# First attention of a two-block layer on one core: scores of pairs 3 to 7 as two full-array float32r products of stacked query parts

## The chip, the core and the metric

The kernel runs on one core of a Trainium2 chip. The metric is device time in microseconds of one execution; three runs of the kernel before gave 1724.00, 1724.09 and 1724.63, median 1724.09.

## What is computed

512 tokens of width 1024 go through a first block (a gated feed-forward layer; a mixer made of sparse attention and retention; a second feed-forward layer) and through a second block with two further attentions. The change touches the sparse attention of the first block, and in it the scores of two of its three branches. With 512 tokens the selected-block branch keeps all 8 blocks and the window branch spans 512, so both are causal softmax attentions of 16 heads of 64, with 2 groups of keys:

```
s_s = jnp.einsum('bghqd,bgqnkd->bghqnk', qc, k_sel) * scale
p_s = _masked_softmax(s_s, mask_s)
o_s = jnp.einsum('bghqnk,bgqnkd->bghqd', p_s, v_sel)
...
s_w = jnp.einsum('bghqd,bgkd->bghqk', qc, kw) * scale
p_w = _masked_softmax(s_w, mask_w)
o_w = jnp.einsum('bghqk,bgkd->bghqd', p_w, vw)
return gc[..., 0:1] * o_c + gc[..., 1:2] * o_s + gc[..., 2:3] * o_w
```

All inputs are float32, and the result is to be near the float32 one.

## The kernel before

All large matrices of the kernel are multiplied in float32r: each operand is split in a high part (a cast to float32r) and a low part (the operand minus its high part), and `mm3` (L1068 to L1072) issues three products with 512 moving columns each. Inside the first attention the products are plain float32 on unsplit tiles instead.

The attention is the loop `for u in range(U0)` on each engine, over 56 units. A head pair `hp` (0 to 7) holds two heads, one in partitions 0 to 63 and one in 64 to 127 of `qT[:, hp, :]`; the keys `kz[:, branch, group, :]` stand in both halves. A unit is one tile `t` of 128 queries of one pair, for one branch or (`BOTH`) for both; it sees `(t+1)*128` keys a branch. In pairs 2 to 7 the six units of a pair are, in this order, called here A to F:

| unit | tile of queries | branches | score columns a head |
|---|---|---|---|
| A | 0 | both | 2 x 128 |
| B | 3 | first | 512 |
| C | 1 | both | 2 x 256 |
| D | 3 | second | 512 |
| E | 2 | first | 384 |
| F | 2 | second | 384 |

Each engine has its own program, and semaphores tie them:

- TensorE (the loop at L1368 on), round u: `scores(u + 2)` (L1307, float32, 64 rows of the array a head, the two heads side by side in different rows; it waits for `p_exp`, since two sets of score banks alternate), then `turn1(u)` (L1319, transposes of the probabilities, head 0 when POOL has weighed them, `p_ready`, head 1 when VectorE has, `p1_ready`; it also waits for the copy of the unit before, `pt_evac`), then `values(u - 1)` (L1345, with 64 columns of the array a head). At the end of a pair come 16 products of the compressed branch (L1355).
- VectorE, round u: `weigh_second(u)` (L2152), at times a result's high or low part (`pair_high` L2142, `pair_low` L2145), then `peaks(u + 2)`: the masked row maxima of head 0 and head 1 (L2113), between them the reciprocals of the sums of unit u + 1 (L2138).
- ScalarE, round u: `exps1(u + 1)` (L818), then `evac1(u)`, which copies the transposes from PSUM to SBUF (L827).
- POOL: `weigh(u)` (L591), head 0's probabilities times reciprocal and gate, after the reciprocals.

An order of units, fixed by hand in `UNITS`, is all that schedules this stretch. Before it stand the projections, behind it the projections for retention.

## Time and profile before

| | |
|---|---|
| median of 3 runs | 1724.09 us |
| the profiled execution | 1723.94 us, of which the span of instructions is 1722.0 us |
| TensorE busy in the span | 98% |
| VectorE, ScalarE, POOL busy | 60%, 37%, 4% |
| granted TensorE clock | 0.998 of 2.4 GHz on average |
| attention of the first block | about 465 to 627 us of the span |

Busy time of an engine counts every stretch in which one of its instructions is under way. Matmuls overlap in the records (the next one begins before the modelled end of the last), so what a matmul costs TensorE is read from the distance of two starts, or from the chain of waits, not from its own duration.

### The profile page before, as it was taken

What the parts mean: (1) busy time and instruction counts of PE and PEld (TensorE: products, weight loads), DVE (VectorE), ACT (ScalarE), POOL (GpSimd) and SP (SyncE); (2) the same over time, 40 slices, a digit from 0 to 9 for tenths busy, and PEclk for the clock granted to TensorE, in tenths of its full rate; (3) what the DMA queues carried; (4) which work ended last, traced back from release to release, by engine and by line L of the source; (5) the groups of instructions that cost most, each with busy time, mean ns of one, the idle gap of its engine ahead of it and who ended that gap; (6) DMA issues with size and microseconds to landing.
All of it is one profiled execution on the core that took longest, in us unless ns stands there. A gap on an engine that the chain in (4) does not pass through costs nothing.

```text
span 1722.0 us, 22517 instructions
## 1 busy us (share of the span) xinstructions
PE 1686.9 (98%) x8985; PEld 1338.6 (78%) x8985; DVE 1027.0 (60%) x1667; ACT 645.1 (37%) x1017; POOL 60.6 (4%) x84
## 2 busy tenths in 40 slices
PE   7999999999999999999999999999999999999899
PEld 6888888787866678768888888888888866677687
DVE  5665444456887756347444457643554587878674
ACT  4222222241257742333222233312222567556830
POOL 0000000000012210000000000000000000002200
PEclk9999999999999999999999999999999999999999
DMA  6655433246300015313333233324332333402322
GB/s 204 207 163 176 133 98 90 74 125 195 94 1 2 2 53 146 96 49 81 104 94 97 89 105 98 91 84 121 89 96 81 101 104 98 132 10 62 92 80 73
DMA packets 235372, 167.61 MB, mean 97 GB/s; under 512 B 10437, under 2 KB 221629, under 8 KB 235141
## 3 DMA queue, kind: packets, MB, share of 16 engines
q1 hardware_dynamic: 232948, 161.98, 32.4%
q10 hardware_dynamic: 2320, 4.20, 0.7%
q8 instruction: 71, 1.16, 0.3%
q14 instruction: 33, 0.26, 0.0%
HBM read 156.31 MB, written 6.30 MB: 94 GB/s over the span
## 4 chain that ended last, share of the span: by engine, by line
PE 87%; DVE 8%; ACT 2%; issue 1%; SPq 1%; DMA 1%; POOL 0%; DVEq 0%; ACTq 0%
PE bank L1070 24%; PE bank L1072 24%; PE bank L1071 24%; PE turned L1319 3%; PE bank L1307 2%; PE bank L1345 2%; PE bank L1492 1%; PE bank L1409 1%; DVE w_lo L1722 1%; DVE Pm L2420 1%; DVE bank L2113 1%; PE bank L1618 1%; PE turned L1398 1%; ACT Pm L1016 1%; PE turned L1128 1%
## 5 line engine op out<-in xcount | busy, mean ns | idle before, releaser
L1070 PE MATMUL bank<-h_hi,w_hi 128*128 128x512 f32 x1200 | 472.6, 394 | 3.0 <-DVE h_lo L1777 1.5
L1071 PE MATMUL bank<-h_lo,w_hi 128*128 128x512 f32 x1200 | 467.3, 389 | 0.0
L1072 PE MATMUL bank<-h_hi,w_lo 128*128 128x512 f32 x1200 | 467.2, 389 | 0.0
L649 ACT ACTIVATE w_hi<-w_raw 128x2048 fp32r<-128x2048 f32 (+3 forms) x134 | 236.8, 1767 | 490.6 <-PE bank L1072 490.0
L1722 DVE TENSOR_TENSOR w_lo<-w_raw,w_hi 128x2048 fp32r<-128x2048 f32 (+3 forms) x133 | 280.0, 2106 | 55.3 <-ACT w_hi L649 52.6
L1070 PEld LDWEIGHTS bank<-h_hi,w_hi 128*128 128x128 f32 x1200 | 225.2, 188 | 60.2 <-issue 11.6
L1072 PEld LDWEIGHTS bank<-h_hi,w_lo 128*128 128x128 f32 x1200 | 225.3, 188 | 47.3
L1071 PEld LDWEIGHTS bank<-h_lo,w_hi 128*128 128x128 f32 x1200 | 225.3, 188 | 46.6 <-issue 0.7
L1070 PE MATMUL bank<-u_hi,w_hi 128*128 128x512 f32 x352 | 137.1, 389 | 0.0
L1071 PE MATMUL bank<-u_lo,w_hi 128*128 128x512 f32 x352 | 137.0, 389 | 0.0
L1072 PE MATMUL bank<-u_hi,w_lo 128*128 128x512 f32 x352 | 136.9, 389 | 0.0
L1728 DVE TENSOR_TENSOR act_f<-bank,rsx 128x512 f32<-128x512 f32 x44 | 30.3, 690 | 164.9 <-PE bank L1072 164.9
L818 ACT ACTIVATE Pm<-bank,mstat 128x512 f32<-128x512 f32 (+3 forms) x176 | 98.4, 569 | 16.1 <-DVE mstat L2113 16.1
L764 ACT ACTIVATE silu<-silu 128x512 f32<-128x512 f32 x44 | 27.8, 632 | 199.5 <-DVE silu L1728 199.5
L1319 PEld LDWEIGHTS turned<-cst,Pm 128*128 128x128 f32 x448 | 48.7, 141 | 51.2 <-DVE Pm L2420 18.5
L827 ACT ACTIVATE PTm<-turned 128x512 f32<-128x512 f32 (+3 forms) x84 | 62.1, 739 | 47.6 <-PE turned L1319 46.7
L2113 DVE CUSTOM_DVE_ANT_0 bank<-bank,mask 128x128 f32<-128x128 f32 (+3 forms) x128 | 61.2, 499 | 27.6 <-PE bank L1307 26.3
L1070 PEld LDWEIGHTS bank<-u_hi,w_hi 128*128 128x128 f32 x352 | 66.1, 188 | 14.6 <-issue 0.8
L1072 PEld LDWEIGHTS bank<-u_hi,w_lo 128*128 128x128 f32 x352 | 66.1, 188 | 13.7
L1071 PEld LDWEIGHTS bank<-u_lo,w_hi 128*128 128x128 f32 x352 | 66.1, 188 | 13.7
L1319 PE MATMUL turned<-cst,Pm 128*128 128x128 f32 x448 | 67.6, 283 | 8.9 <-DVE Pm L2420 5.4
L1978 DVE SCALAR_TENSOR_TENSOR x<-bank,x 128x512 f32<-128x512 f32 x32 | 22.1, 691 | 90.2 <-PE bank L1072 90.2
(425 smaller groups left out, 2359.9 us busy)
## 6 DMA issues: line engine op xcount, KB each, us to landing
w_raw<-in_w_in SPq DMA_DIRECT2D x28, 1024.0 KB, 5.5
w_raw<-in_ffn_w_gate SPq DMA_DIRECT2D x44, 512.0 KB, 4.0
w_raw<-in_ffn_w_up SPq DMA_DIRECT2D x44, 512.0 KB, 5.3
w_raw<-in_ffn_w_down SPq DMA_DIRECT2D x32, 704.0 KB, 4.6
ada_w<-in_ada_w SPq DMA_DIRECT2D x16, 768.0 KB, 6.6
w_raw<-in_w_in SPq DMA_DIRECT2D x19, 512.0 KB, 4.2
w_raw<-in_w_out SPq DMA_DIRECT2D x8, 1024.0 KB, 5.0
w_raw<-in_w_branch_nsa SPq DMA_DIRECT2D x8, 512.0 KB, 5.5
```

The source lines that it names most:

```text
L649: act.activation(w_hi[s % 2][:, 0:n], w_raw[s % 2][:, 0:n], ACT.Copy).then_inc(s_hi, 1)
L818: last = act.activation(Pm[u % 2][:, i, c], score_bank(u)[i][:, c], ACT.Exp, bias=mstat[:, u % 2, 2 + m:3 + m], scale=scale, accum_out=mst ...
L827: act.activation(PTm[u % 2][:, 0:maps, 0:n], turned[:, 0:maps, 0:n], ACT.Copy).then_inc(sem("pt_evac"), 1)
L1070: pe.matmul(o, l[0], r[0], start=first, stop=False)
L1071: pe.matmul(o, l[0], r[1], start=False, stop=False)
L1072: return pe.matmul(o, l[1], r[0], start=False, stop=last)
L1307: ins = pe.matmul(bank[2 * (u % 2) + e][:, span(t, i)], qT[r, hp, t * P:(t + 1) * P], kz[r, b, g, 0:n], start=True, stop=True)
L1319: ins = pe.transpose(bank[4 + i][:, b * P:(b + 1) * P], Pm[u % 2][:, i, b * P:(b + 1) * P], ident)
L1345: ins = pe.matmul(place(e, t), vtok[:, b, c:c + 64], PTm[u % 2][:, e, k * P:(k + 1) * P], start=u in FIRST and k == 0, stop=False)
L1722: dve.tensor_sub(w_lo[s % 2][:, 0:n], w_raw[s % 2][:, 0:n], w_hi[s % 2][:, 0:n]).then_inc(s_lo, 1)
L1728: free(dve.tensor_mul(dst, take()[:, 0:n], rsx[:, 0:n]))
L2113: return dve.tensor_tensor_reduce(s_, s_, add, -scale, 3.0e38, ALU.add, ALU.min, mstat[:, u % 2, m:m + 1])
```

## The change

Pairs 3 to 7 get their queries as stacked float32r tiles. For head e of pair hp, `q_stack[hp][e]` has 128 partitions: the 64 rows of the head hold the high part, and the other 64 rows the low part of the same queries. As the keys stand in both halves of `kz`, one product over all 128 rows with `k_high` gives (high + low query) times high key, and a second one with `k_low`, added in the same bank, gives the rest. A head's scores are so 2 float32r products of full height, and the unit of two heads has 4, in place of 2 float32 products (4 where the unit has both branches) that use half the rows each. Branches of one unit are one product now, also in pair 2, where the products stay float32.

The parts are made inside the loop, by 14 casts on ScalarE (`stack_high`, behind `evac1(u)`) and 14 subtractions on VectorE (`stack_low`, behind `peaks(u + 2)`, one round later): 4 for the keys of the two groups (128 x 512 elements each) and 10 for the queries (64 x 512 each). Those of pair 3 are made in four successive rounds from F of pair 1 to C of pair 2, those of pair 4 from F of pair 2 to C of pair 3, and for pairs 5, 6 and 7 there are two, in the rounds of F and A of the two pairs ahead. `scores` of these pairs waits in addition for `stack_low`. The tiles lie where the attention's result parts `a_hi`, `a_lo` of the same pair go later, and where queries and mask buffers are no longer read; no transfer is added.

```diff
--- before.py
+++ after.py
@@ -442,6 +442,18 @@
         U0 = len(UNITS)
         score_bank = lambda u: bank[2 * (u % 2):2 * (u % 2) + 2] if u < U0 else bank[2 - 2 * (u % 2):4 - 2 * (u % 2)]
         FIRST = [min(u for u in range(U0) if UNITS[u][0] == hp) for hp in range(8)]
+        STACKED = 3
+        q_stack = {hp: [at(f"q_stack{hp}{e}", [P, S], F32R, ARENA + (16 * e + 2 * hp) * KB) for e in range(2)] for hp in range(STACKED, 8)}
+        k_high = [at("k_high0", [P, 2, S], F32R, N0 + 34 * KB), at("k_high1", [P, 2, S], F32R, N0 + 4 * KB)]
+        k_low = [at("k_low0", [P, 2, S], F32R, N0)[:, :, :], at("k_low1", [P, 2, GROUPS, S], F32R, N0 + 24 * KB)[:, :, 1, :]]
+        stack_at, stacked, stack_need = {}, [], {}
+        for hp in range(STACKED, 8):
+            parts = [("k", hp // 4, b) for b in range(2)] if hp in (STACKED, 4) else []
+            parts += [("q", hp, e) for e in range(2)]
+            for i, part_ in enumerate(parts):
+                stack_at[FIRST[hp - 1] - 1 + i] = len(stacked)
+                stacked.append(part_)
+            stack_need[hp] = len(stacked)
         FULL_AT = {COMPRESSED: 0}
         for hp in range(1, 8):
             FULL_AT[max(u for u in range(U0) if UNITS[u][0] == hp)] = hp
@@ -843,11 +855,24 @@
                 act.wait_ge(sem("pt_full"), u + 1)
                 act.activation(pTc[:, t, :, :].rearrange("p j q -> p (j q)"), bank[4][:, :], ACT.Copy).then_inc(sem("pt_evac"), 1)
 
+            def stack_high(i):
+                kind, a, b = stacked[i]
+                if kind == "k":
+                    if a and b == 0:
+                        act.wait_ge(sem("stack_low"), stack_need[STACKED])
+                    ins = act.activation(k_high[a][:, b, :], kz[:, b, a, :], ACT.Copy)
+                else:
+                    own = slice(64 * b, 64 * b + 64)
+                    ins = act.activation(q_stack[a][b][own, :], qT[own, a, :], ACT.Copy)
+                ins.then_inc(sem("stack_high"), 1)
+
             exps1(0)
             for u in range(U0):
                 if u + 1 < U0:
                     exps1(u + 1)
                 evac1(u)
+                if u in stack_at:
+                    stack_high(stack_at[u])
                 if u == 2:
                     act.wait_ge(sem("gelu_in"), 1)
                     act.activation(gl[1][:, :], gl[0][:, :], ACT.Tanh, scale=0.7978845608028654).then_inc(sem("gelu_tanh"), 1)
@@ -1301,11 +1326,20 @@
                     ins.then_inc(sem("s_full"), 1)
                     return
                 n, g = (t + 1) * P, hp // 4
-                for i, b in enumerate(branches(br)):
+                if hp >= STACKED:
+                    k = branches(br)
+                    k = slice(k[0], k[-1] + 1)
+                    pe.wait_ge(sem("stack_low"), stack_need[hp])
                     for e in range(2):
-                        r = slice(64 * e, 64 * e + 64)
-                        ins = pe.matmul(bank[2 * (u % 2) + e][:, span(t, i)], qT[r, hp, t * P:(t + 1) * P], kz[r, b, g, 0:n],
-                                        start=True, stop=True)
+                        o, q = bank[2 * (u % 2) + e][:, 0:widths(u)], q_stack[hp][e][:, t * P:(t + 1) * P]
+                        pe.matmul(o, q, k_high[g][:, k, 0:n], start=True, stop=False)
+                        ins = pe.matmul(o, q, k_low[g][:, k, 0:n], start=False, stop=True)
+                    ins.then_inc(sem("s_full"), 1)
+                    return
+                for e in range(2):
+                    r, k = slice(64 * e, 64 * e + 64), branches(br)
+                    ins = pe.matmul(bank[2 * (u % 2) + e][:, 0:widths(u)], qT[r, hp, t * P:(t + 1) * P], kz[r, k[0]:k[-1] + 1, g, 0:n],
+                                    start=True, stop=True)
                 ins.then_inc(sem("s_full"), 1)
 
             def turn(u, blocks, maps):
@@ -2152,6 +2186,16 @@
                     ins = dve.tensor_scalar(p_, p_, mstat[:, u % 2, 8 * i + 7:8 * i + 8], gates[:, t, g1:g1 + 1], ALU.mult, ALU.mult)
                 tick(ins, "p1_ready")
 
+            def stack_low(i):
+                kind, a, b = stacked[i]
+                dve.wait_ge(sem("stack_high"), i + 1)
+                if kind == "k":
+                    ins = dve.tensor_sub(k_low[a][:, b, :], kz[:, b, a, :], k_high[a][:, b, :])
+                else:
+                    own, other = (slice(64 * e, 64 * e + 64) for e in (b, 1 - b))
+                    ins = dve.tensor_sub(q_stack[a][b][other, :], qT[own, a, :], q_stack[a][b][own, :])
+                tick(ins, "stack_low")
+
             dve.wait_ge(sem("gates_ready"), 4)
             peaks(0)
             peaks(1)
@@ -2181,6 +2225,8 @@
                     pair_low(FULL_AT[u - 4])
                 if u + 2 < U0:
                     peaks(u + 2)
+                if u - 1 in stack_at:
+                    stack_low(stack_at[u - 1])
                 if u == 2:
                     gelu_out()
                 if u == 6:
```

What this does to the order on VectorE, in pair 3, from head 1's maxima of E to the weighing of E. `bank0` to `bank3` are score banks, `Pm` probabilities, `mstat` row statistics. Before:

```order
L2113 ISA bank1,mstat_51<-bank1,mask_100 128x384
L2113 ISA mstat_51 128x1
L2152 TENSOR_SCALAR Pm1_126<-Pm1_126,mstat_51,gates_102 128x512
L2145 TENSOR_TENSOR a_lo_95<-bank6,a_hi_94 128x512
L2113 ISA bank2,mstat_51<-bank2,mask_100 128x384
L2113 ISA mstat_51 128x1
L2138 RECIPROCAL mstat_51<-mstat_51 128x2
L2113 ISA bank3,mstat_51<-bank3,mask_100 128x384
L2113 ISA mstat_51 128x1
L2152 TENSOR_SCALAR Pm0_125<-Pm0_125,mstat_51,gates_102 128x384
```

Now (the lines of the changed kernel are numbered anew):

```order
L2147 ISA bank1,mstat_51<-bank1,mask_100 128x384
L2147 ISA mstat_51 128x1
L2196 TENSOR_TENSOR q_stack40_265<-qT_96,q_stack40_265 64x512
L2186 TENSOR_SCALAR Pm1_126<-Pm1_126,mstat_51,gates_102 128x512
L2179 TENSOR_TENSOR a_lo_95<-bank6,a_hi_94 128x512
L2147 ISA bank2,mstat_51<-bank2,mask_100 128x384
L2147 ISA mstat_51 128x1
L2172 RECIPROCAL mstat_51<-mstat_51 128x2
L2147 ISA bank3,mstat_51<-bank3,mask_100 128x384
L2147 ISA mstat_51 128x1
L2196 TENSOR_TENSOR q_stack41_266<-qT_96,q_stack41_266 64x512
L2186 TENSOR_SCALAR Pm0_125<-Pm0_125,mstat_51,gates_102 128x384
```

Each of the two subtractions stands ahead of the weighing of head 1 that the transposes of units D and E wait for, and the later of them is the last of those that pair 4's first scores wait for.

And on TensorE, where pair 4 begins: the score products of A, and behind them the transposes of E of pair 3. Before:

```order
L1307 MATMUL bank<-kz,qT 128x128 [waits p_exp]
L1307 MATMUL bank<-kz,qT 128x128 x3
L1319 MATMUL turned<-cst,Pm_125 128x128 [waits pt_evac,p_ready]
L1319 MATMUL turned<-cst,Pm_125 128x128 x2
L1319 MATMUL turned<-cst,Pm_125 128x128 [waits p1_ready]
L1319 MATMUL turned<-cst,Pm_125 128x128 x2
L1345 MATMUL bank<-PTm_128,vtok 64x128 [waits pt_evac]
L1345 MATMUL bank<-PTm_128,vtok 64x128 x7
```

Now:

```order
L1335 MATMUL bank<-k_high_274,q_stack_265 128x256 [waits stack_low,p_exp]
L1336 MATMUL bank<-k_low_276,q_stack_265 128x256
L1335 MATMUL bank<-k_high_274,q_stack_266 128x256
L1336 MATMUL bank<-k_low_276,q_stack_266 128x256
L1353 MATMUL turned<-cst,Pm_125 128x128 [waits pt_evac,p_ready]
L1353 MATMUL turned<-cst,Pm_125 128x128 x2
L1353 MATMUL turned<-cst,Pm_125 128x128 [waits p1_ready]
L1353 MATMUL turned<-cst,Pm_125 128x128 x2
L1379 MATMUL bank<-PTm_128,vtok 64x128 [waits pt_evac]
L1379 MATMUL bank<-PTm_128,vtok 64x128 x7
```

Four float32 products of 128 columns have become four float32r products of 256 columns, with one wait more, and every transpose and value product of the round stands behind that wait.

## Rows read from the trace of the kernel before

**Rows 1.** The page: the span, and TensorE's busy time.

```profile
span 1722.0 us, 22517 instructions
...
PE 1686.9 (98%) x8985; PEld 1338.6 (78%) x8985; DVE 1027.0 (60%) x1667; ACT 645.1 (37%) x1017; POOL 60.6 (4%) x84
```

**Rows 2.** Chain of waits, 545 to 600 us: start, us, engine and line.

```profile
by line: PE bank L1307 33.6%; PE turned L1319 32.5%; PE bank L1345 29.8%; PE bank L1355 4.8%
...
561.66 1.06 PE bank L1307 x4
...
564.33 0.84 PE bank L1307 x4
...
567.22 0.85 PE bank L1307 x4
...
570.12 0.65 PE bank L1307 x8
...
572.59 1.06 PE bank L1307 x4
...
578.59 1.06 PE bank L1307 x4
```

**Rows 3.** Two stretches: PE, PEld, DVE, ACT, POOL busy us, clock, DMA.

```profile
560.00:577.00 17.00, 17.00 (x170) 11.87 (x172) 12.56 (x49) 13.59 (x39) 4.96 (x8) 1.00 0.01 2
577.00:594.00 17.00, 17.00 (x172) 11.87 (x172) 12.57 (x49) 13.61 (x39) 4.96 (x8) 1.00 0.01 1
```

**Rows 4.** Timeline, TensorE: float32r, 512 columns, first behind products of 64 columns' width.

```profile
626.75 0.50 PE L1070 MATMUL bank<-h_hi,w_hi 128*128 128x512 f32 x1
627.09 0.40 PE L1071 MATMUL bank<-h_lo,w_hi 128*128 128x512 f32 x1
627.32 0.39 PE L1072 MATMUL bank<-h_hi,w_lo 128*128 128x512 f32 x1
```

**Rows 5.** Timeline, TensorE: float32r, 256 columns, behind products of 64 rows.

```profile
685.94 0.39 PE L1070 MATMUL bank<-w_hi,h_hi 128*128 128x256 f32 x1
686.16 0.28 PE L1071 MATMUL bank<-w_lo,h_hi 128*128 128x256 f32 x1
686.28 0.29 PE L1072 MATMUL bank<-w_hi,h_lo 128*128 128x256 f32 x1
```

**Rows 6.** Narrow timelines: first transpose behind a score product, two places.

```profile
1553.91 0.39 PE L1607 MATMUL bank<-kp_lo,q_rope 128*128 128x512 f32 x1
1554.14 0.29 PE L1319 MATMUL turned<-cst,Pm 128*128 128x128 f32 x1
...
582.04 0.33 PE L1319 MATMUL turned<-cst,Pm 128*128 128x128 f32 x1
```

**Rows 7.** The second attention's own splits of 64 x 512: one line of each engine.

```profile
L982 ACT ACTIVATE q_rope<-qm x4: 616/624/628, 1518.5 to 1543.4; 64x512 fp32r<-64x512 f32 x4
...
L2317 DVE TENSOR_TENSOR q_rope<-qm,q_rope x4: 685/686/686, 1521.1 to 1552.6; 64x512 fp32r<-64x512 f32 x4
```

**Rows 8.** Timeline, VectorE, from the maxima of D on, pair 5.

```profile
579.70 0.70 DVE L2113 CUSTOM_DVE_ANT_0 bank<-bank,mask 128x512 f32<-128x512 f32 x1 [1.26 <-PE bank L1307]
...
580.99 0.93 DVE L2152 TENSOR_SCALAR Pm<-Pm,mstat,gates 128x256 f32<-128x256 f32 x2
...
582.55 0.57 DVE L2113 CUSTOM_DVE_ANT_0 bank<-bank,mask 128x384 f32<-128x384 f32 x1
...
585.16 0.57 DVE L2113 CUSTOM_DVE_ANT_0 bank<-bank,mask 128x384 f32<-128x384 f32 x1
...
586.18 0.59 DVE L2152 TENSOR_SCALAR Pm<-Pm,mstat,gates 128x384 f32<-128x384 f32 x1
587.74 0.30 DVE L2113 CUSTOM_DVE_ANT_0 bank<-bank,mask 128x128 f32<-128x128 f32 x1 [0.97 <-PE bank L1307]
```

**Rows 9.** Timeline, POOL: the weighing of C, same pair.

```profile
580.59 1.19 POOL L591 TENSOR_SCALAR Pm<-Pm,mstat,gates 128x256 f32<-128x256 f32 x2 [2.46 <-DVE mstat L2138]
```

**Rows 10.** Timeline, weight loads of TensorE beside rows 4.

```profile
626.86 0.19 PEld L1071 LDWEIGHTS bank<-h_lo,w_hi 128*128 128x128 f32 x1
```

## The prediction, made before the changed kernel ran

> **What bounds the kernel now.** I began with the page: TensorE is busy for 98% of the span [rows 1], so a change on another engine is paid only where TensorE is made to wait. Then the chain of waits over the stretch in which pairs 3 to 6 run. The reader is to see that it names TensorE alone: scores (L1307) 33.6%, transposes (L1319) 32.5%, values 29.8% and the compressed branch 4.8% make the whole chain [rows 2]. Third the sums of two stretches of 17 us, a pair each (D to D is 578.59 - 561.66 = 16.93 us): TensorE 17.00 of 17, VectorE 12.6, ScalarE 13.6, POOL 5.0, clock 1.00 [rows 2, 3]. So time taken from the scores is time gained, until another engine comes last, and VectorE has 4.4 us of idle time a pair, ScalarE 3.4 us. Last the timelines, for the prices and for where that idle time lies.
>
> **Scores, before.** From the last product before to the first transpose behind, the chain gives 0.65 us for A, 1.06 each for B, C and D, 0.84 for E and 0.85 for F [rows 2]; those shown are D, E, F, A, B and the next D, and the piece of C is as long as B's. A pair is 0.65 + 3 x 1.06 + 1.69 = 5.52 us.
>
> **Scores, after.** Nothing before has just these four products; the nearest rows are float32r products of the same height. With 512 columns, behind products in a narrower mode as the values are, the first costs 627.09 - 626.75 = 0.34 us, the next 0.23 [rows 4], and the last, up to a float32 transpose, 1554.14 - 1553.91 = 0.23 [rows 6]. B, C and D become 0.34 + 3 x 0.23 = 1.03. With 256 columns it is 0.22 and then 0.12 [rows 5], so A is 0.22 + 3 x 0.12 = 0.58. 384 columns I take in the middle, 0.28 and 0.175: E and F are 0.81 each. A pair is 0.58 + 3.09 + 1.62 = 5.29 us, a gain of only 0.23. The reason is in the starts: before, both heads' products ran side by side, so four of them cost hardly more than four columns of float32r work do one behind the other. A second gain lies behind the scores: the first transpose is recorded with 0.33 us after 64-row products and with 0.29 after full-height ones [rows 6], which I read as 0.04 us earlier for the rest, 6 x 0.04 = 0.24 a pair. Together 0.47 us a pair, 2.4 us over five pairs. In pair 2 the joined branches of A halve the count of products at the same columns; between no gain and 0.1 us, I take none. Bounds for the five pairs: 1.2 us if the transposes gain nothing; and if the first product cost no more than the others (0.23 for 0.34, 0.12 for 0.22) a further 6 x 0.1 x 5 = 3 us, so 5.4.
>
> **The splits.** They are priced by the second attention, which does the same with tiles of 64 x 512: 0.62 us on ScalarE, 0.69 us on VectorE [rows 7]. On VectorE the next instruction begins about 0.09 before the end of the last, so one subtraction takes 0.60 us of the queue. There are 14 of each: in pairs 2 and 3 four a pair, in pairs 4, 5 and 6 two, in pair 7 none. Loads, stores and POOL's instructions do not change in number.
>
> ScalarE: one cast stands ahead of the exponentials of B, the next ahead of those of C, and where there are four also ahead of D's and E's. 0.5 to 0.6 us each are 1.1 to 2.3 us a pair, in 3.4 us of idle time [rows 3]. I cost it at nothing by itself: the scores that wait for those exponentials come a round later. Without that cover each would show up to 0.6.
>
> VectorE: I follow the rows of one pair [rows 8].
> - First subtraction, behind the maxima of C: VectorE then waits 1.26 us for the scores of D. Free.
> - Second, ahead of the weighing of C: that starts at 581.59 instead of 580.99 and ends at 582.52. The transposes of C begin at 582.04 [rows 6], and those of head 1, half of 1.0 us later, at 582.5, with faster scores at 582.4. I take 0.2 us of waiting. POOL's half, which ends at 580.59 + 1.19 = 581.78 [rows 9], is in time. Two subtractions then vanish: behind the weighing of E there are 0.97 us of idle time before the maxima of the next A.
> - Third, ahead of the weighing of D: now 1.2 us late, its end comes about 0.25 us behind the point at which head 1's transposes of D want it.
> - Fourth, behind the maxima of F: these ended at 586.18, so it starts at about 587.4 and ends at 588.0. The next A is the first unit of the pair whose parts these are, and its scores wait for all four. A's scores began at 570.12 - 0.07 + 16.93 = 586.98 [rows 2]; with the stalls and gains of this pair they are wanted at about 587.2. TensorE waits 0.8 us, and the transposes and values of the round are queued behind it.
>
> So pairs 4, 5 and 6 lose 0.2 us each, pairs 2 and 3 0.2 + 0.25 + 0.8 = 1.25 each: 0.6 + 2.5 = 3.1 us. The bounds: none, if the slack is a little larger than I read; all 14 subtractions in full, 14 x 0.60 = 8.4.
>
> **The sum**, against the profiled execution: 1723.94 - 2.4 + 3.1 = 1724.6 us. The median of the runs is 0.15 above that execution, so 1724.7.
>
> **A rule weighed against the rows.** While one float32r product runs (it began at 626.75), the weights of the next are already being loaded at 626.86, over the same rows of the array, and the next product starts 0.34 and then 0.23 us on, not a load of 0.19 after the end of the last [rows 4, 10]. The Trainium skill, page "TensorE: Matmul & The Clock Gate", section "The mechanism" in Part 3, says that a weight load overlaps with running matmuls only where the row groups differ. By that rule giving up the two halves exposes four loads a unit. The rows speak against it.
>
> **Rivals.**
> 1. *Gain and waits cancel* (my forecast): 1724.7. For it: VectorE has only a few hundredths idle between the maxima of D and the weighing of E. Chance 0.58.
> 2. *The waits are hidden.* My times for the wants of TensorE carry errors of 0.2 us, as large as the smaller stalls, and a late TensorE gives VectorE slack. Then 1723.94 - 2.4 = 1721.5. Against it: the fourth subtraction, 0.8 us late. Chance 0.28.
> 3. *VectorE becomes the bound: slower.* The place is rounds C to F, where VectorE is full. If every subtraction delays the maxima, and these the exponentials and the next scores, 8.4 us come in: 1723.94 - 2.4 + 8.4 = 1729.9. It is slower by the measure below from 5.8 us of waits on. Against it: idle times of 1.26 and 0.97 us a pair, next to the first subtraction and behind the rest [rows 8]. Chance 0.08.
> 4. *No dearer first product, and no waits: faster.* 1723.94 - 5.4 = 1718.5. Against it: 0.34 and 0.22 are what such a first product cost in both places [rows 4, 5]. Chance 0.04.
> 5. *Exposed weight loads: slower.* Four loads of 0.19 us [rows 10] in 30 units are 22.8 us: 1723.94 - 2.4 + 22.8 = 1744.3. This is what the rule above would do. Chance 0.02.
>
> **How the numbers follow.** A measurement of this kernel can tell about 0.2% from no change, 3.4 us: faster is below 1720.7, slower above 1727.5. Faster is rival 4 alone, 0.04; slower are rivals 3 and 5, 0.10; within it 0.86. The range takes in rival 2 at its lower end, 1721.5, and at its upper end the waits nearly doubled, to 5.6 us: 1727.2.
>
> **What would show it.** In the changed profile a unit of 512 columns takes 1.03 us from its first score product to the first transpose, E and F 0.81, A 0.58. TensorE has idle time before transposes of C in pairs 4 to 6 of about 0.2 us, put down to VectorE (L2186 there), and before the scores of A of pairs 3 and 4 of about 0.8 us, put down to the subtraction (L2196). From D to D, pair 6 to pair 7 should take less than 16.93 us, by 0.2 to 0.5, and pair 2 to pair 3 more, by about 1. The prediction is wrong if A's scores do not wait there (rival 2), if the 512-column unit takes under 0.95 or over 1.2 us (rivals 4, 5), or if VectorE shows no idle time before the maxima of A (rival 3).

## Result, and the profile after

The changed kernel takes 1726.89 us (median of 20 runs, 1725.91 to 1727.75) against 1724.14 us (20 runs, 1722.73 to 1726.11): ratio 1.0016, interval 1.0010 to 1.0022. That is 2.75 us more, inside the 3.4 us that the prediction called no change. It is a small slowdown all the same, clear of the noise of the runs. The forecast was 1724.7 us, 0.6 us above the kernel before.

The page of the changed kernel, first lines. TensorE's share is still 98% [rows 1]; VectorE has 1681 instructions where it had 1667, which are the 14 subtractions.

```profile
span 1725.1 us, 22479 instructions
PE 1686.5 (98%) x8937; PEld 1347.3 (78%) x8937; DVE 1036.7 (60%) x1681; ACT 653.1 (38%) x1031; POOL 62.9 (4%) x84
```

To compare the kernels I use one **stretch**: from the first score product of B of pair 2 to the first projection product behind the attention. Before it ran from 522.23 to 626.75, 104.52 us; after, from 523.04 to 629.44, 106.40 us. So 1.88 us of the difference lie there. The profiled execution of the changed kernel began the attention 0.75 us later (466.36 for 465.61), where nothing is changed. In the twelve further profiles of this study that start lies anywhere from 464.6 to 466.9, so it is chance of one execution. In the medians some 0.9 us of the 2.75 lie outside the stretch, and no run says where.

The waits of TensorE in the attention from pair 2 on, changed kernel (the line that waited, what released it, us in total, times, longest). Before, only the last row and one of POOL of 0.3 us stood there.

```profile
engine line waited for: us in total, times, longest us
PE bank L1335 <- DVE q_stack L2196: 2.0, 2, 1.0
PE turned L1353 <- POOL Pm L603: 1.9, 6, 0.6
PE turned L1353 <- ACT PTm L839: 0.2, 1, 0.2
```

The first row was forecast: the scores of A of pairs 3 and 4 wait for the last subtraction. The second was forecast at the right place, the transposes of C, but with VectorE as the one that ends it; it is POOL. The waits forecast at the transposes of D are too short to be in this list; the starts of TensorE's instructions show them (table under after_one_operand).

The scores themselves are as the prediction had them. The timeline of TensorE in pair 3, unit C (two branches of 256 columns), changed kernel (start, us, engine and line; PEld is a weight load):

```profile
543.50 0.50 PE L1335 MATMUL bank<-k_high,q_stack 128*128 128x512 f32 x1
543.61 0.19 PEld L1336 LDWEIGHTS bank<-k_low,q_stack 128*128 128x128 f32 x1
543.84 0.40 PE L1336 MATMUL bank<-k_low,q_stack 128*128 128x512 f32 x1
...
544.07 0.39 PE L1335 MATMUL bank<-k_high,q_stack 128*128 128x512 f32 x1
...
544.30 0.39 PE L1336 MATMUL bank<-k_low,q_stack 128*128 128x512 f32 x1
...
544.53 0.60 PE L1353 MATMUL turned<-cst,Pm 128*128 128x128 f32 x4
```

Read the starts of the products: 0.34 for the first product, then 0.23 three times, 1.03 us for the unit, where it was 1.06. E and F take 0.80 to 0.82 (they were 0.84 and 0.85), A 0.55 to 0.58 (0.65).

The round in which C is transposed, pair 5, the lines of POOL and VectorE. This answers to [rows 8, 9].

```profile
583.78 1.61 POOL L603 TENSOR_SCALAR Pm<-Pm,mstat,gates 128x256 f32<-128x256 f32 x2 [2.33 <-DVE mstat L2172]
...
584.18 0.14 DVE L2147 DVE_READ_ACCUMULATOR2_ANT mstat<- 128x1 f32 x1
584.36 0.69 DVE L2196 TENSOR_TENSOR q_stack<-qT,q_stack 64x512 fp32r<-64x512 f32 x1
...
585.08 0.78 DVE L2186 TENSOR_SCALAR Pm<-Pm,mstat,gates 128x256 f32<-128x256 f32 x2
...
585.45 1.12 PE L1353 MATMUL turned<-cst,Pm 128*128 128x128 f32 x8 [0.23 <-POOL Pm L603]
```

POOL's two weighings of C take 1.61 us; they took 1.19 [rows 9]. The single instructions, from the view of the tile `Pm` on POOL in this round, are the key to it. Changed kernel (durations least, median, greatest):

```profile
L603 POOL TENSOR_SCALAR Pm<-Pm,mstat,gates x2: 557/817/1077, 583.8 to 584.3; 128x256 f32<-128x256 f32 x2
```

Kernel before:

```profile
L591 POOL TENSOR_SCALAR Pm<-Pm,mstat,gates x2: 553/606/659, 580.6 to 581.1; 128x256 f32<-128x256 f32 x2
```

The first instruction is the same. The second, which now runs while VectorE subtracts, takes 1.08 us instead of 0.66.

The same rows show what the subtraction takes of VectorE's queue, and the prediction had that wrong. Before, the weighing of C started together with the last read of the maxima's result (`DVE_READ_ACCUMULATOR2_ANT`), at 580.99 [rows 8]:

```profile
580.99 0.14 DVE L2113 DVE_READ_ACCUMULATOR2_ANT mstat<- 128x1 f32 x1
```

Now the read starts at 584.18 and the weighing at 585.08, 0.90 us later, where 0.60 had been forecast: the subtraction starts 0.03 behind the end of the read, and the weighing 0.03 behind the end of the subtraction. With a part of the keys in the same place, pair 2, it is 531.82 - 531.21 = 0.61 us:

```profile
531.21 0.14 DVE L2147 DVE_READ_ACCUMULATOR2_ANT mstat<- 128x1 f32 x1
531.21 0.69 DVE L2193 TENSOR_TENSOR k_low<-kz,k_high 128x512 fp32r<-128x512 f32 x1
531.82 0.81 DVE L2186 TENSOR_SCALAR Pm<-Pm,mstat,gates 128x256 f32<-128x256 f32 x2
```

Over the whole changed kernel the four parts of the keys take 0.61 to 0.70 us of the queue, the ten of the queries 0.89 to 1.06. The kernel before has the second case too, in the very instruction from which the price was taken (rows 7), 1542.80 - 1541.91 = 0.89 us:

```profile
1541.91 0.14 DVE L2113 DVE_READ_ACCUMULATOR2_ANT mstat<- 128x1 f32 x1
1542.08 0.69 DVE L2317 TENSOR_TENSOR q_rope<-qm,q_rope 64x512 fp32r<-64x512 f32 x1
1542.80 0.16 DVE L2138 RECIPROCAL mstat<-mstat 128x1 f32<-128x1 f32 x1
```

Why the 64 x 512 parts do not overlap with their neighbours and the 128 x 512 parts do, no run shows.

The chain of waits shows what POOL costs (start, us, what; from pair 5 to 6 of the changed kernel). The two pieces of POOL lie on it, 1.62 us each, once per pair; the chain of before named TensorE alone [rows 2].

```profile
583.78 1.62 POOL Pm L603 x2
585.40 0.04 issue
585.45 1.12 PE turned L1353 x8
...
600.60 1.62 POOL Pm L603 x2
602.23 0.04 issue
602.27 1.12 PE turned L1353 x8
```

The last part of the queries of pair 3 in the same view:

```profile
537.71 0.76 DVE q_stack L2196
538.46 0.14 issue
538.60 0.36 PE bank L1335
```

### The profile page after: what moved, and what is told of

It reads as the page before. It is cut to its first block, busy times and chain, and to the rows that moved or that the text cites. A ratio compares the mean times of both kernels' runs of the same rounds, so it can differ in the third digit from the quotient of the medians.

```text
span 1725.1 us, 22479 instructions
## 1 busy us (share of the span) xinstructions
PE 1686.5 (98%) x8937; PEld 1347.3 (78%) x8937; DVE 1036.7 (60%) x1681; ACT 653.1 (38%) x1031; POOL 62.9 (4%) x84
## 3 DMA queue, kind: packets, MB, share of 16 engines
q8 instruction: 71, 1.16, 0.3%
## 4 chain that ended last, share of the span: by engine, by line
PE 89%; DVE 6%; ACT 2%; issue 1%; SPq 1%; DMA 0%; POOL 0%; DVEq 0%; ACTq 0%
PE bank L1095 25%; PE bank L1097 25%; PE bank L1096 25%; PE turned L1353 2%; PE bank L1379 2%; PE bank L1526 1%; DVE bank L2147 1%; PE bank L1443 1%; PE bank L1335 1%; DVE Pm L2466 1%; PE bank L1652 1%; PE turned L1432 1%; ACT Pm L1041 1%; PE bank L1336 1%; PE turned L1153 1%
```

## The experiments

Each kernel was timed in 11 runs beside the kernel before. Theory at the outset: the products gain 2.4 us, VectorE's queue gives it back. Rivals: the casts or the ScalarE queue cost something; VectorE and POOL disturb each other. Table of all of them; "stretch" is as above (104.52 before), "medians" the difference between the medians of the kernel and of the kernel before beside it.

| kernel | stretch, us | against 104.52 | medians | ratio, interval |
|---|---|---|---|---|
| before_again | 104.54 | +0.02 | -0.44 | 0.9998 (0.9990 to 1.0007) |
| products_only | 101.88 | -2.64 | -2.45 | 0.9985 (0.9976 to 0.9994) |
| casts_only | 104.42 | -0.10 | -0.41 | 1.0000 (0.9991 to 1.0009) |
| splits_only | 107.23 | +2.71 | +3.61 | 1.0018 (1.0009 to 1.0027) |
| one_operand | 106.49 | +1.97 | +2.76 | 1.0013 (1.0004 to 1.0021) |
| after_again | 106.54 | +2.02 | +2.34 | 1.0013 (1.0004 to 1.0022) |
| after_one_operand | 105.72 | +1.20 | +1.21 | 1.0006 (0.9997 to 1.0015) |
| four_early | 105.68 | +1.16 | +0.78 | 1.0006 (0.9997 to 1.0015) |
| low_on_pool | 102.95 | -1.57 | -0.68 | 0.9995 (0.9987 to 1.0004) |
| ahead_of_maxima | 103.22 | -1.30 | -1.14 | 0.9994 (0.9985 to 1.0002) |
| ahead_again | 102.73 | -1.79 | -1.01 | 0.9991 (0.9982 to 1.0000) |
| keys_on_pool | 102.70 | -1.82 | -1.64 | 0.9992 (0.9983 to 1.0000) |

The stretch, which leaves out the chance of the rest of the kernel, and the medians agree within 0.9 us. Repeats of one kernel differ in the stretch by 0.02 us (before), 0.14 us (the changed one) and 0.49 us (ahead_of_maxima).

**before_again.** The kernel before, unchanged.

> The kernel before, a second trace of it. The stretch from the first score product of B of pair 2 to the first projection product behind the attention took 104.5 us before and 106.4 in the changed kernel. All theories: 104.5 again to 0.1, the ratio 1.000. Of the changed kernel's longer span 0.8 us lay ahead of the attention, where nothing is changed: if that is chance of one execution, the start of the attention moves by up to 1 us here too.

It came out so: the stretch repeats to 0.02 us, and the attention begins 0.2 us later.

**products_only.** No casts, no subtractions, no wait; the score products of pairs 3 to 7 read float32r tiles of the same shape that stand ready, so the scores' values are left out.

```
-                        o, q = ..., q_stack[hp][e][:, t * P:(t + 1) * P]
-                        pe.matmul(o, q, k_high[g][:, k, 0:n], ...)
-                        ins = pe.matmul(o, q, k_low[g][:, k, 0:n], ...)
+                        o, q = ..., h_hi[:, hp, t * P:(t + 1) * P]
+                        pe.matmul(o, q, h_hi[:, k, 0:n], ...)
+                        ins = pe.matmul(o, q, h_lo[:, k, 0:n], ...)
```

> Leaves the splits out: the scores of pairs 3 to 7 are the two full-height float32r products, but on the high and low parts of the layer's input, which stand ready, so the scores are not those of the queries and keys. Theory (products gain 0.5 us a pair, VectorE's subtractions lose more): stretch 104.5 - 2.6 = 101.9 us, the time 2.6 us below the kernel before, no wait at A or at the transposes of C. Rival 1 (the products themselves are no gain, with dearer first products): 103.5 or more.

The stretch is 101.88 us: the products by themselves gain 2.64 us, 0.53 to 0.55 a pair. This is the one version faster than before beyond its interval, and it is the mark against which the others show what the splits cost.

**casts_only.** Products in float32 as before, the 14 casts on ScalarE, no subtractions.

```
-                if u - 1 in stack_at:
-                    stack_low(stack_at[u - 1])
```

> As splits_only, without the 14 subtractions: only ScalarE's casts. Theory: covered by ScalarE's idle time, stretch 104.5 to 104.7, POOL's weighing of C back at 1.19 us. Rival 3 (the casts delay the exponentials and these the scores): 105.5 or more.

Nothing: 104.42 us. The casts are free, as the prediction had them, and POOL's weighing of 128 x 256 stays at 0.61 us on average.

**splits_only.** Products in float32, casts and subtractions in the places of the changed kernel.

```
-                if hp >= STACKED:
+                if False:
                     k = branches(br)
```

> Keeps the 14 casts and 14 subtractions at their places, but the scores of pairs 3 to 7 are the float32 products of before and wait for none of them; the parts of the second key group go to the buffers of the first. Theory (VectorE's queue and the port it shares with POOL delay the transposes of C and D, the wait for the last part is separate): stretch 104.5 + 2 x 0.5 + 3 x 0.3 = 106.4 at most, 105.5 at least. POOL's weighing of C in pairs 4 to 6 takes 1.6 us in place of 1.19. Rival 2 (the time is lost only by the wait of A's scores for the last part): 104.5.

At 107.23 us it is 0.8 us beyond the upper end of the theory, 106.4. The waits of TensorE from pair 2 on:

```profile
PE turned L1353 <- POOL Pm L603: 1.4, 5, 0.6
PE turned L1353 <- DVE Pm L2186: 0.6, 2, 0.3
PE turned L1353 <- ACT PTm L839: 0.2, 1, 0.2
```

The slow POOL stands here too, with the old products, and not in casts_only: it comes with the subtractions. Here no scores wait for the fourth part; it delays the weighing of E instead, and E's transposes in pairs 2 and 3 lose 0.5 us each. The question became whether the place in VectorE's queue costs the time, or the disturbance of POOL.

**one_operand.** As splits_only, with a maximum over one operand in place of each subtraction. The low parts are left out.

```
-                    ins = dve.tensor_sub(k_low[a][:, b, :], kz[:, b, a, :], k_high[a][:, b, :])
+                    ins = dve.reduce_max(k_low[a][:, b, 0:1], kz[:, b, a, :], AX)
...
-                    ins = dve.tensor_sub(q_stack[a][b][other, :], qT[own, a, :], q_stack[a][b][own, :])
+                    ins = dve.reduce_max(q_stack[a][b][other, 0:1], qT[own, a, :], AX)
```

> As splits_only, but each subtraction is replaced by a maximum over one of its two operands, 64 x 512, which leaves the low parts out (the float32 score products don't read them). VectorE's queue holds about the same time, but only one operand is read from SBUF. Theory (VectorE and POOL disturb each other when VectorE reads two operands in SBUF): POOL's weighing of C is 1.2 us again instead of 1.6, the waits at C's transposes put down to POOL disappear, and the stretch is 105.0 to 106.0 us against 107.23 with the subtractions. Rival (any VectorE work beside POOL's weighing slows it, or the loss is the queue alone): POOL's weighing of C stays at 1.5 to 1.6 us and the stretch within 0.4 us of 107.2. If the loss is the queue alone, POOL may be at 1.2 us and the stretch still within 0.4 us of 107.2.

The maximum lasts 0.68 us, as long as an undisturbed subtraction (0.69). POOL's two instructions of the same round of pair 5, and then TensorE's waits:

```profile
L603 POOL TENSOR_SCALAR Pm<-Pm,mstat,gates x2: 557/558/558, 583.5 to 584.0; 128x256 f32<-128x256 f32 x2
```

```profile
PE turned L1353 <- DVE Pm L2186: 0.5, 2, 0.2
PE turned L1353 <- POOL Pm L603: 0.3, 1, 0.3
PE turned L1353 <- ACT PTm L839: 0.2, 1, 0.2
```

So POOL at 1.08 us is not due to VectorE being busy. The maximum differs from the subtraction in two things, though: it reads one operand in place of two, and it writes one column in place of 512. The write alone is no explanation. In the changed kernel, earlier in the attention, a `tensor_tensor` of VectorE with one operand in PSUM and one in SBUF writes 512 columns to SBUF, and POOL's weighing beside it takes 0.66 us, as it does at this shape (128 x 384) in every other place of this kernel but one (0.87, beside VectorE's own weighing):

```profile
514.15 0.69 DVE L2126 TENSOR_TENSOR sc<-bank,cst 128x512 f32<-128x512 f32 x1
514.32 0.66 POOL L603 TENSOR_SCALAR Pm<-Pm,mstat,gates 128x384 f32<-128x384 f32 x1 [4.37 <-DVE mstat L2172]
```

That leaves the second operand in SBUF. POOL is now even faster than before (0.56 for 0.66), since VectorE's weighing no longer runs beside it. The stretch, 106.49 us, lies 0.74 below splits_only, less than expected (105.0 to 106.0): 1.97 us stay with the queue alone. Both are true, and with the old products the queue is the larger part. The maxima of 64 x 512 take 0.88 to 0.89 us of the queue and those of 128 x 512 0.60, so this difference does not come from the second operand.

**after_again.** The changed kernel once more.

> The changed kernel as it is, a second time beside the others. Stretch 106.2 to 106.6 us, POOL's weighing of C at 1.6 us, two waits of A's scores of 1.0 us each; median 1726.0 to 1727.6. If the waits of A's scores or the length of POOL's weighing differ from the first profile by over 0.2 us, they are chance and not of the change.

Stretch 106.54, two waits of 1.0 us, medians +2.34: as the first time.

**after_one_operand.** The products of products_only, the waits and casts of the changed kernel, and the maxima of one_operand. The low parts and the scores' values are left out.

> The changed kernel with its waits and casts, but each subtraction is replaced by a maximum over one operand, and the score products read other float32r tiles of the same shape (so the low parts and the scores' values are left out). The waits that this leaves are those of VectorE's queue alone. Theory (one VectorE instruction of 0.68 us ahead of the weighing of C holds the transposes by 0.2 to 0.3 us a pair, and the rest of the 0.45 us that each pair lost in the changed kernel is POOL's slower weighing; the last part still makes A's scores of pairs 3 and 4 wait 0.8 to 1.0 us): the stretch is 101.9 + 5 x 0.25 + 2 x 0.9 = 104.9 us, within 0.4, POOL's weighing of C 1.2 us, median near 1725.0. Rival (the queue alone makes the whole wait, POOL only ends last by chance): waits at C's transposes stay at 0.4 us or more a pair, put down to VectorE, and the stretch is 105.9 us or above, median near 1726.5.

105.72 us: between the two theories. Waits of TensorE:

```profile
PE bank L1335 <- DVE q_stack L2196: 1.8, 2, 0.9
PE turned L1353 <- DVE Pm L2186: 0.6, 3, 0.2
PE turned L1353 <- POOL Pm L603: 0.3, 1, 0.3
```

The round of C in pair 5, TensorE's transposes of the two heads:

```profile
584.11 0.60 PE L1353 MATMUL turned<-cst,Pm 128*128 128x128 f32 x4
...
584.92 0.66 PE L1353 MATMUL turned<-cst,Pm 128*128 128x128 f32 x4 [0.22 <-DVE Pm L2186]
```

Eight in a row take 1.08 us (ahead_of_maxima, below) and four 0.60, so each adds 0.12, and the second four could have begun at 584.11 + 4 x 0.12 = 584.59 at the latest; they began at 584.92. The loss is 0.33 us where the record shows 0.22 of idle time, because the last transpose before the wait is recorded until its end. From here to the first value product (585.51) another 0.06 us is lost, 0.39 in all.

With the two kernels set against products_only, unit by unit, the time lost at each place is this (us):

| place | prediction | changed kernel | after_one_operand |
|---|---|---|---|
| transposes of C, pairs 2 and 3 | 0.2 each | 0.47, 0.48 | 0.09, 0.09 |
| transposes of C, pairs 4, 5, 6 | 0.2 each | 0.45 each | 0.39 each |
| transposes of D, pairs 2 and 3 | 0.25 each | 0.07, 0.17 | 0.20, 0.33 |
| scores of A, pairs 3 and 4 | 0.8 each | 1.05 each | 0.99 each |
| all, with small differences elsewhere | 3.1 | 4.52 | 3.84 |

The difference of 0.68 us, where two traces of one kernel differed by 0.14, is what VectorE's second operand costs, and some 0.6 of it lie in pairs 2 and 3. There the part ahead of the weighing of C is one of the keys: it takes 0.60 us of the queue and by itself loses 0.09 us. In pairs 4 to 6 it is one of the queries, takes 0.89 and loses 0.39; POOL only ends 0.06 later still. The rival of the expectation (POOL ends last by chance) is right there and wrong in pairs 2 and 3.

**four_early.** The four-part sequences of pairs 3 and 4 one round earlier, the rest as it is.

```
-                stack_at[FIRST[hp - 1] - 1 + i] = len(stacked)
+                stack_at[FIRST[hp - 1] - len(parts) // 2 + i] = len(stacked)
```

> The four-part sequences of pairs 3 and 4 begin one round earlier; nothing is left out. Theory (the last part is late for A's scores, and that alone makes the two waits): the waits of A's scores of pairs 3 and 4, 2.0 us together in the profile after, vanish; one or two further subtractions now lie beside maxima of other units, so up to 0.3 us comes back at transposes. The stretch from B's scores of pair 2 to the first projection product, 106.4 us in the profile after, becomes 104.4 to 105.2; median 1725.2. Rival (VectorE is full over the whole pair, so the wait only moves): A's waits are replaced by waits of as much at the transposes before them, and the stretch stays within 0.5 us of 106.4, the median near 1726.9.

Both waits of A's scores are gone from the list, 2.1 us by the table. The stretch falls by only 0.7 to 105.68. In pair 2 there are now losses of 0.45 at A's transposes, 0.6 at C's and 0.4 at D's, in pair 3 0.4 and 0.5 at C's and D's. The stretch lies between the two theories: some of the wait was the lateness of one part, more of it moved to other places.

**ahead_of_maxima.** Each subtraction stands ahead of the maxima of its round, where VectorE waits for scores, and no longer behind them; the four-part sequences begin two rounds earlier.

```
-                stack_at[FIRST[hp - 1] - 1 + i] = len(stacked)
+                stack_at[FIRST[hp - 1] - (3 if len(parts) == 4 else 1) + i] = len(stacked)
...
+                if u - 1 in stack_at:
+                    stack_low(stack_at[u - 1])
                 if u + 2 < U0:
                     peaks(u + 2)
-                if u - 1 in stack_at:
-                    stack_low(stack_at[u - 1])
```

> Every subtraction is moved ahead of the maxima of its round, into the time in which VectorE waits for scores, and the sequences start earlier (four-part ones by two rounds, two-part ones stay); nothing is left out. Theory (the loss is the place of the subtractions: in VectorE's queue ahead of the weighing of C, and beside POOL's weighing of C, which went from 1.19 to 1.61 us): POOL's weighing of C is back at 1.2 us except where a subtraction still meets it, the waits at C's transposes fall below 0.1 us a pair, the stretch is 102.0 to 103.5 us and the median 1722 to 1723.5, below the kernel before. Rival (VectorE has too little room wherever they stand, 14 x 0.72 us): the stretch stays at 104.6 or above and the median at 1725 or above.

The round of C in pair 5 again:

```profile
580.04 1.20 POOL L603 TENSOR_SCALAR Pm<-Pm,mstat,gates 128x256 f32<-128x256 f32 x2 [2.28 <-DVE mstat L2172]
...
580.45 0.94 DVE L2186 TENSOR_SCALAR Pm<-Pm,mstat,gates 128x256 f32<-128x256 f32 x2
...
581.31 1.08 PE L1353 MATMUL turned<-cst,Pm 128*128 128x128 f32 x8
```

POOL is back at 1.20, VectorE weighs at once, and TensorE has no idle time. 103.22 us and a median of 1723.05: as the theory had it. It beats the changed kernel by 3.5 us. Of the 1.34 us that it still lies above products_only, 0.84 are lost by the end of C's round of pair 2, in the first four-part sequence. The edit changes two things, the place in the round and the start of the four-part sequences, and no run has the first without the second. In pairs 4 to 6, where only the place changed, C's transposes lose 0.21, 0 and 0 us (all 0 in ahead_again) in place of 0.45 each, so there the place by itself does it. For pairs 2 and 3 the two are not separated.

**ahead_again.** The same kernel a second time.

> ahead_of_maxima a second time, to narrow its interval: stretch 103.2 +- 0.2 us, median 1722.3 to 1723.5, ratio 0.999 to 0.9998 against the kernel before.

102.73 us, 0.3 beyond the error that I gave; in the first run C of pairs 4 and 7 lost 0.2 us each and here it did not. This profile has an accident outside the stretch, which shows when windows are read with the clock. Columns: window, its length, then busy time of TensorE, weight loads, VectorE, ScalarE, POOL, then the granted clock, DMA share, GB/s. The kernel is ahead_again:

```profile
518.80:520.20 1.40, 1.40 (x13) 1.07 (x12) 0.85 (x4) 1.26 (x3) 0.56 (x1) 0.56 0.00 0
520.20:522.40 2.20, 2.20 (x10) 1.22 (x8) 1.47 (x9) 0.77 (x4) 0.16 (x1) 0.51 0.04 7
```

ahead_of_maxima, the same code:

```profile
518.80:520.20 1.40, 1.40 (x17) 0.94 (x16) 0.85 (x4) 1.27 (x3) 0.56 (x1) 1.00 0.00 0
520.20:522.40 2.20, 2.20 (x24) 1.57 (x24) 2.20 (x12) 2.20 (x9) 0.56 (x1) 1.00 0.03 7
```

For over 3 us the granted clock is at the lower level, 1.2 of 2.4 GHz, and from the first scores to B of pair 2 there pass 58.24 us instead of 56.75. keys_on_pool had the same drop. It is one more reason to compare stretches and not spans.

**low_on_pool.** The 14 subtractions on POOL, behind its weighing of the same round.

```
+                if u - 1 in stack_at:
+                    stack_low(stack_at[u - 1], attended(u))
```

> The 14 subtractions are on POOL, behind its weighing in the same rounds, instead of on VectorE; nothing is left out. If VectorE's queue is what costs (theory A), the waits at C's transposes go away and the stretch is 102.5 to 104 us. If the two engines disturb each other (theory B), VectorE's weighings or POOL's own instructions become longer while a subtraction of two operands in SBUF runs on POOL; a subtraction of 64 x 512 there lasts 1.2 us or more (POOL's weighing of 128 x 256 is 0.6), the last part is later still, A's scores of pairs 3 and 4 wait 1.5 us or more each, and the stretch is 105 to 108 us.

POOL's instructions in the attention from pair 2 on (count, busy us, mean ns, idle before):

```profile
L614 POOL TENSOR_TENSOR q_stack<-qT,q_stack 64x512 fp32r<-64x512 f32 x10 | 12.8, 1281 | 2.6 <-ACT q_stack L880 2.0
L611 POOL TENSOR_TENSOR k_low<-kz,k_high 128x512 fp32r<-128x512 f32 x4 | 5.1, 1284 | 0.7 <-ACT k_high L877 0.3 <-POOL Pm L603 0.2
```

1.28 us each, almost twice VectorE's time, but on an engine with time to spare. A's scores do not wait, C's transposes lose 0.2 us a pair, and the stretch is 102.95 us. VectorE's weighings of 128 x 512 go from 0.65 to 0.69 us, so the disturbance works this way round too, but it is small. Theory A of the expectation holds, and B's late last part was wrong.

**keys_on_pool.** As ahead_of_maxima, with the keys' four subtractions on POOL.

```
+                if u - 1 in stack_at and stacked[stack_at[u - 1]][0] == "k":
...
+                    pool.tensor_sub(k_low[a][:, b, :], kz[:, b, a, :], k_high[a][:, b, :]).then_inc(sem("stack_key"), 1)
```

> As ahead_of_maxima (the queries' subtractions in VectorE's idle time ahead of the maxima), with the four subtractions of the keys on POOL; nothing is left out. In ahead_of_maxima the four-part sequence of pair 3 lost 0.86 us and the rest went at nearly the pace of products_only. Theory (only the four-part sequences are too much for VectorE's idle time, and POOL has time for the keys): pair 2 loses under 0.3 us, the stretch is 102.0 to 102.7 us against 103.2, the median 1721.8 to 1722.8, 2 us below the kernel before. Rival (a subtraction on POOL, 1.28 us with two operands, blocks VectorE's work beside it): VectorE's instructions beside it lengthen, pair 2 loses 0.6 us or more, and the stretch stays at 103.0 or above.

102.70 us, which is the stretch of ahead_again. Pair 2 still loses 0.70 us (0.81 in ahead_again). The number of the theory came out, its reason did not: moving the keys gained 0.1 us in pair 2 at most. The waits put the loss down to POOL's weighing of C, once with 0.6 us, but that weighing is as fast as ever (0.66); it starts late. Counted from the first score product of B of pair 2, C's maxima begin at 4.49 us in place of 3.83 in products_only, behind a part of the queries (3.88 to 4.56), D's at 7.35 in place of 6.51, behind the other, and POOL's weighing of C at 8.48 in place of 7.77. So the two parts of the queries, which stayed on VectorE ahead of the maxima, hold it by this reading; no run moved them alone.

No version is faster than the kernel before by more than its interval with all the work done; the three best reach an interval that ends at 1.0000 to 1.0002. Their stretches are 1.3 to 1.8 us shorter than before, which is more than the 0.5 us by which repeats differ.

## Why the prediction came out as it did

- **What bounds the kernel.** TensorE, as forecast; what the units of the table gain and lose is the whole difference of the stretch (after: -2.64 + 4.52 = +1.88, where 4.52 is the difference from products_only).
- **The scores.** Right in every term: 1.03 forecast and measured for B, C and D, 0.81 against 0.80 to 0.82, 0.58 against 0.55 to 0.58, the dearer first product of 0.34 us included. The gain of the first transpose was taken as 0.04; with 512 columns the unit gains 0.09 in all, so 0.06. Together 2.64 against 2.4 us.
- **The weight loads.** They stay hidden: the second product begins 0.34 us behind the first and its weights are already being loaded at 543.61, 0.11 behind the first product's start. Rival 5 did not happen.
- **The casts.** Free, shown by casts_only.
- **What a subtraction takes of VectorE's queue.** This is one of the two steps that failed. The prediction took 0.60 us for each, because the next instruction "begins about 0.09 before the end of the last". That holds for the keys (0.61 to 0.70). The queries' parts, ten of the fourteen, take 0.89 to 1.06: they overlap with neither neighbour. No run changed this alone, but two things show what it costs. In after_one_operand, where POOL is undisturbed, C's transposes lose 0.09 us behind a part of the keys and 0.39 behind one of the queries, a difference of the size of 0.89 - 0.60. And all queue waits of that kernel make 3.84 us in place of 3.1.
- **What the subtraction does to POOL.** This is the other step. The prediction said that POOL "is in time" at 581.78, as if its 1.19 us could not change; they became 1.62. The cost is 4.52 - 3.84 = 0.68 us.
- **The second subtraction, at C.** Right in place, 0.2 forecast, 0.45 to 0.48 measured, by both steps: POOL in pairs 2 and 3, the queue with 0.06 of POOL on top in pairs 4 to 6.
- **The third, at D.** Right in place, 0.25 forecast, 0.07 and 0.17 measured. The wait at C just before had already pushed TensorE back; where that wait is 0.09, in after_one_operand, D's is 0.20 and 0.33.
- **The fourth, at A's scores.** Right in place, 0.8 forecast, 1.05 measured. In pair 3 the subtraction, itself 0.74 us long there, takes 0.95 of the queue, and 0.14 us of issue lie between its end and TensorE's start.
- **The sum.** 3.1 us of waits forecast, 4.5 measured; net +0.7 against +1.88 in the stretch, and +2.75 in the medians. The gain, 0.24 us larger than forecast, hid part of the error. The range, drawn up to waits of 5.6 us, held the median by 0.3 us, and "no change" came out because 3.4 us is wide; the net itself was forecast at well under half of what it was. That much was luck. The tests were named from D to D: pair 2 to 3 is 1.28 us longer than before (about 1 forecast), pair 6 to 7 0.1 us shorter (0.2 to 0.5 forecast), since the gain of 0.55 meets a loss of 0.45.
- **The rivals.** Hidden waits (rival 2) fell: both waits stood in the profile. VectorE as the bound (rival 3) did too, as such: the pairs with two subtractions lost 0.45 us, not 2 x 0.60. In the four-part pairs the waits only partly go away when the parts begin a round earlier (four_early): 2.4 us lost up to A's scores of pair 4 in place of 3.2.

The rule that would have caught the step on POOL is in the Trainium skill, page "SBUF — State Buffer", section "Who interferes with whom": a VectorE instruction with two inputs in SBUF contends with a GpSimd instruction that reads SBUF, while `tensor_reduce` on this chip never does. The runs agree on both: 1.08 us beside the subtraction, 0.56 beside the maximum. They agree less with what the same page says in its section "Summary: rules for kernel authors", that of such a pair the second one to issue blocks fully until the first finishes. POOL's instruction is recorded as the earlier one (584.32 to the subtraction's 584.36) and is the one that is slowed, and it ends 0.35 us behind the subtraction's end, though alone it needs 0.56.

## What to carry to other kernels

When work is added to an engine's queue, look at every engine that runs beside it, not only at those that wait for it: here an instruction on VectorE lengthened one on POOL that TensorE waited for. Put added work into the time in which its engine waits for its own input, ahead of the instruction that waits; the same 14 subtractions cost 4.5 us behind the maxima, and 0.85 to 1.34 us ahead of them with the four-part sequences two rounds earlier. Price added work by what it takes of the queue, from the start that the next instruction would have had to the start that it has, read in a row of the same shape: 0.69 us of duration were 0.61 us of the queue in one case and 0.89 in the other. Where a gain is small against the whole (2.6 of 1724 us), compare a stretch between two marks of the trace, and time the gain and the cost apart, each with the other left out.

## What the runs showed of the hardware

- POOL's `tensor_scalar` of 128 x 256 takes 0.56 us beside VectorE's masked maxima or a one-operand maximum, 0.66 beside VectorE's own weighing of that shape, 0.79 to 0.87 where VectorE's weighings began first (low_on_pool, ahead_of_maxima), 1.08 beside a subtraction of 64 x 512 with both operands in SBUF, 1.14 beside one of 128 x 512. VectorE's second weighing of C is 0.57 us beside POOL's and 0.40 when POOL's has ended.
- The subtraction of 64 x 512 is 0.69 us on VectorE where POOL's weighing of 128 x 256 runs beside it. Where POOL's weighing began 0.45 us earlier, POOL keeps its time (0.77 for 128 x 512, 0.66 for 128 x 384) and the subtraction takes 0.85 and 0.74. On POOL it takes 1.28 us.
- Between the last read of the maxima and the weighing, a subtraction or a maximum of 128 x 512 takes 0.60 to 0.61 us of VectorE's queue, one of 64 x 512 0.88 to 0.90, though all of them last 0.68 to 0.69. Where POOL's weighing began 0.45 us or more earlier and still runs, the subtractions take up to 0.70 and up to 1.06.
- A recorded idle time of 0.22 us before the second four transposes went with a loss of 0.39 us in the stretch.
- TensorE's granted clock fell to the lower level for over 3 us (within 518.8 to 522.4) in two of fourteen profiles, behind stretches in which it had been busy for 1.4 of 2.8 us (516.0 to 518.8); the same stretch with the same idle time kept 1.00 in others.
